# Decoder layer on eight cores: two column sums of the second norm placed elsewhere, and the last down unit loaded in two halves

### Which function is being tuned?

```python
n1 = modulate(rmsnorm(h, g_ffn1), sh1, sc1)
h = h + 0.5 * gt1 * swiglu(n1, w1_ffn1, w3_ffn1, w2_ffn1)
n = modulate(rmsnorm(h, g_mix), sh2, sc2)           # the second norm
proj = n @ w_in                                      # queries, keys, values, indexer
# stick-breaking attention y_sb and sparse attention y_d over the top 128 keys
h = h + gt2 * ((g_sb * (y_sb @ w_proj_sb) + g_d * (y_d @ w_proj_dsa)) @ w_out)
n3 = modulate(rmsnorm(h, g_ffn2), sh3, sc3)
h = h + 0.5 * gt3 * swiglu(n3, w1_ffn2, w3_ffn2, w2_ffn2)
```

### What was edited?

`norm_sum(0)` is issued after the third down tile of the second token half instead of the second. `norm_sum(1)` is issued between the first and second unit of the third query product, behind the turn. The last down unit's rows are laid out by output column halves, loaded by two transfers of 512 KB with a semaphore each, and the last products of each column half wait for their transfer alone.

```diff
@@ load(v), SyncE @@
-                if v in (V_XA, V_XB):
+                if v == V_END - 1:
+                    for c, done in enumerate((ring_in[slot], last_in)):
+                        at = slice(c * HALF_SLOT, (c + 1) * HALF_SLOT)
+                        sp_q.dma_start(ring[slot][:, at], stream[v - 2][:, at]).then_inc(done, 16)
+                elif v in (V_XA, V_XB):
@@ TensorE @@
-                    if th == 1 and o == 1:
+                    if th == 1 and o == 2:
                         norm_sum(0)
...
             group(V_QI, 4, 0, 0, n_own)
             group(V_QS, 4, 6, 0, n_own)
-            norm_sum(1)
             pe.wait_ge(staged, 1)
             turn(stage[:, 1, :], 3, 0, q_turned)
-            group(V_QD, 4, 0, 256, n_own)
+            group(V_QD, 4, 0, 256, n_own, None, {1: lambda: norm_sum(1)})
...
+            def tile_columns(w, c):
                 d = slice(c * HALF, (c + 1) * HALF)
+                return w[:, 0:S][:, d], w[:, S:2 * S][:, d]
...
                 hu = 2 * V_D + k
-                pe.wait_ge(*arrived(hu))
+                if k < KF - 2:
+                    pe.wait_ge(*arrived(hu))
...
             for c in range(2):
-                for k in (KF - 2, KF - 1):
-                    ins = down_half(c, k, raw_half(2 * V_D + k))
+                if c == 0:
+                    pe.wait_ge(*arrived(2 * V_D + KF - 2))
+                else:
+                    pe.wait_ge(last_in, 16)
+                w = raw_half(2 * V_D + KF - 2 + c)
+                for r in range(2):
+                    ins = down_half(c, KF - 2 + r, (w[:, r * S:r * S + HALF], w[:, r * S + HALF:(r + 1) * S]))
                 ins.then_inc(down_own, 1)
@@ host @@
-    down2 = np.asarray(w2_ffn2)[0].reshape(UP_PAIRS, 2, P, D)
+    down2 = np.asarray(w2_ffn2)[0].reshape(UP_PAIRS, 2, P, D).transpose(0, 2, 1, 3)
+    down2_last = down2[-1:].reshape(1, P, 2, 2, 2, HALF).transpose(0, 1, 4, 2, 3, 5).reshape(1, P, SLOT)
...
-        + [wide_units(up2_first), up2_pairs, down2.transpose(0, 2, 1, 3).reshape(UP_PAIRS, P, SLOT)], axis=0)
+        + [wide_units(up2_first), up2_pairs, down2[:-1].reshape(UP_PAIRS - 1, P, SLOT), down2_last], axis=0)
```

More of the change, by code:

```diff
@@ L275, in layer_kernel @@
         ring_in = [sem(f"ring_in{i}") for i in range(SLOTS - len(x_in))] + x_in
+        last_in = sem("last_in")
         hu_hi, hu_lo, w_used = sem("hu_hi"), sem("hu_lo"), sem("w_used")
@@ L1582, in down_half @@
             def down_half(c, k, w):
+                return own_pair(ps[:, 6 + c, 0:HALF], mid_own[:, k, :], w, k == 0, k == KF - 1)
+            def tile_columns(w, c):
                 d = slice(c * HALF, (c + 1) * HALF)
-                return own_pair(ps[:, 6 + c, 0:HALF], mid_own[:, k, :], (w[:, 0:S][:, d], w[:, S:2 * S][:, d]), k == 0,
-                                k == KF - 1)
+                return w[:, 0:S][:, d], w[:, S:2 * S][:, d]
             for k in range(KF):
@@ L1597, in _ @@
                     for c in range(2):
-                        ins = down_half(c, k, w)
+                        ins = down_half(c, k, tile_columns(w, c))
                     ins.then_inc(w_used, 1)
             for c in range(2):
-                for k in (KF - 2, KF - 1):
-                    ins = down_half(c, k, raw_half(2 * V_D + k))
+                if c == 0:
[5 more added lines that the diff above has]
+                    ins = down_half(c, KF - 2 + r, (w[:, r * S:r * S + HALF], w[:, r * S + HALF:(r + 1) * S]))
                 ins.then_inc(down_own, 1)
```

### What did one profiled run look like?

How to read it: one execution, slowest core, us unless ns; L and a number is a source line. 1 busy time by engine, 2 the same in 40 slices (tenths; PEclk the granted TensorE clock), 3 DMA queues, 4 the chain that set the end, 5 groups by cost and what they waited for, 6 DMA issues and landing times.

```text
span 574.6 us, 8176 instructions; the slowest of 8 cores (571.9 to 574.6 us)
## 1 busy us (share of the span) xinstructions
PE 555.6 (97%) x2995; PEld 435.5 (76%) x2995; DVE 315.0 (55%) x484; ACT 171.7 (30%) x229; POOL 31.8 (6%) x43
## 2 busy tenths in 40 slices
PE   3699999999999999999999999999999999999997
PEld 3588888888888888888888888896968897653354
DVE  2799777677677677653121122279948876241111
ACT  5333532322332232232121121345533244420000
POOL 2000000000000000000000000337400000000000
PEclk8599999999999999999999999999999999999999
DMA  6999656977977977954655545108776699999995
GB/s 170 284 335 340 210 202 211 301 246 242 304 245 252 304 232 264 302 169 150 220 177 198 202 156 202 74 0 250 265 219 240 213 292 311 330 335 348 333 327 184
DMA packets 24518, 138.49 MB, mean 241 GB/s; under 512 B 2848, under 2 KB 3104, under 8 KB 12320
## 3 DMA queue, kind: packets, MB, share of 16 engines
q1 hardware_dynamic: 24480, 137.99, 73.7%
HBM read 137.71 MB, written 0.26 MB: 240 GB/s over the span
## 4 chain that ended last, share of the span: by engine, by line
PE 84%; DMA 9%; SPq 3%; DVE 2%; issue 1%; ACT 1%; POOL 0%; DVEq 0%; ACTq 0%; POOLq 0%
PE ps L1158 19%; PE ps L1157 19%; PE ps L1159 19%; PE ps L1341 8%; DMA ring<-stream 6%; SPq L373 3%; PE ps L1220 2%; PE ps L1224 2%; PE ps L1219 2%; PE ps L1305 2%; PE ps L1307 2%; PE ps L1306 2%; DMA first_raw<-first_up 2%; DMA h<-xT 1%; PE ps L1213 1%
## 5 line engine op out<-in xcount | busy, mean ns | idle before, releaser
L808 DVE TENSOR_TENSOR w_lo<-raw,w_hi 128x2048 fp32r<-128x2048 f32 x29 | 66.5, 2293 | 115.7 <-ACT w_hi L553 115.7
L1157 PE MATMUL ps<-n_hi,w_hi 128*128 128x512 f32 x312 | 121.4, 389 | 0.0
L1158 PE MATMUL ps<-n_lo,w_hi 128*128 128x512 f32 x312 | 121.4, 389 | 0.0
L1159 PE MATMUL ps<-n_hi,w_lo 128*128 128x512 f32 x296 | 115.1, 389 | 0.0
L553 ACT ACTIVATE w_hi<-raw 128x2048 fp32r<-128x2048 f32 x29 | 55.4, 1911 | 80.5 <-PE ps L1159 80.2
L1157 PE MATMUL ps<-mid,w_hi 128*128 128x512 f32 (+1 forms) x200 | 72.9, 364 | 0.0
L1158 PE MATMUL ps<-mid,w_hi 128*128 128x512 f32 (+1 forms) x200 | 72.7, 364 | 0.0
L1159 PE MATMUL ps<-mid,w_lo 128*128 128x512 f32 (+1 forms) x200 | 72.7, 364 | 0.0
L768 DVE SCALAR_TENSOR_TENSOR ada_ring<-ada_ring,sc 128x1024 f32<-128x1024 f32 x56 | 66.5, 1221 | 3.9 <-DMA ada_ring<-ada_rest 3.3
L1157 PEld LDWEIGHTS ps<-n_hi,w_hi 128*128 128x128 f32 x312 | 58.6, 188 | 12.2
L1158 PEld LDWEIGHTS ps<-n_lo,w_hi 128*128 128x128 f32 x312 | 58.6, 188 | 12.2
(11 more groups left out here) (265 smaller groups left out, 696.5 us busy)
## 6 DMA issues: line engine op xcount, KB each, us to landing
ring<-stream SPq DMA_DIRECT2D x58, 1024.0 KB, 13.6
ada_ring<-ada_rest SPq DMA_DIRECT2D x56, 512.0 KB, 8.6
raw<-up SPq DMA_DIRECT2D x18, 1024.0 KB, 7.8
raw<-down SPq DMA_DIRECT2D x11, 1024.0 KB, 6.0
slab<-ada_head SPq DMA_DIRECT2D x8, 1024.0 KB, 21.2
first_raw<-first_up SPq DMA_DIRECT2D x8, 512.0 KB, 21.9
h<-xT SPq DMA_DIRECT2D x4, 512.0 KB, 8.8
ring<-xv SPq DMA_DIRECT2D x2, 912.0 KB, 5.6
```

The source lines that it names most:

```text
L808: v.tensor_tensor(w_lo[u % 2][:], raw[u % 2][:], w_hi[u % 2][:].bitcast(F32), ALU.subtract).then_inc(lo_done, 1)
L1157: pe.matmul(dst, whi, xhi, start=first, stop=False, skip_group_check=True)
L1158: pe.matmul(dst, whi, xlo, start=False, stop=False, skip_group_check=True)
L1159: return pe.matmul(dst, wlo, xhi, start=False, stop=last, skip_group_check=True)
```

### How long did it take before?

| what | value |
|---|---|
| median of 3 runs | 577.04 us (575.56 to 577.19) |
| the profiled execution's own time | 576.17 us |
| its span, slowest core | 574.6 us |
| spans of the eight cores | 571.9 to 574.6 us |
| TensorE busy | 555.6 us, 97% |
| VectorE, ScalarE, GpSimd busy | 315.0, 171.7, 31.8 us |
| read from memory | 137.71 MB, 240 GB/s over the span |
| chain that ended last | TensorE 84%, DMA 9%, SyncE's queue 3%, VectorE 2% |

### What did the forecast say?

TensorE, busy 97% of the span, was taken to bound the kernel almost everywhere. 0.8 us at the norm and 0.5 to 1.0 us at the end, overlapping, made 1.2 us: 575.8 us from 577.04, range 574.5 to 577.3 us.

### Faster or slower?

Change in run time: -0.21%.

| | before | after |
|---|---|---|
| median of 10 runs | 576.9 us | 575.22 us |
| ratio, after to before | | 0.9979 (95% interval 0.9970 to 0.9988) |
| profiled execution, its own time | 576.17 us | 575.17 us |
| its span, slowest core | 574.6 us | 573.6 us |
| TensorE busy | 555.6 us | 555.5 us |

The change makes the kernel 0.21% faster, 1.2 us by the ratio. The medians are 1.7 us apart, which is the far end of the ratio's interval. One of the ten executions of each kernel took much longer (622.81 and 640.37 us, the latter with a granted clock of 0.853 to 0.895 on four cores), and the ratio leaves them out. The work on TensorE is the same; what went are pauses.

A forecast was written before the change was run, and what follows sets the result against it.

The forecast's parts named there:

- The two sums give 0.5 and 0.3 us: Around the second norm: filling the first column sum's gap gives 0.5 us, moving the second sum 0.3 us, 0.8 us in all.
- the turn waiting for ScalarE's copy: Third query product: with the second sum moved, the staged product's turn may wait a little for ScalarE; no size given.
- Most of it is carried to the end: From the norm to the kernel's end: loads freed earlier start the full DMA stretch earlier, carrying most of the 0.8 us.
- The last unit's wait and half its products are hidden, 0.5 to 1.0 us: Last down product: the split gains about 1.0 us if loads set the end, 0.5 us if TensorE does.
- the way to the other side: Last load and index scores: 4 KB rows slow the last transfer, the later second norm makes VectorE late; then 578.0 us.
- the sum of 1.2 us: Whole kernel: the norm's gain and the last unit's gain overlap, as the last load may not move; together 1.2 us.
- the norm's term: Around the second norm: the two column sum moves together win 0.8 us.
- The second norm's later readiness: Second norm: ready some 0.4 us later, which its first user, several microseconds off, does not feel.

### Why was the prediction right in its sum and wrong in its terms?

**The main cause.** The second half's column sum no longer holds TensorE up. Before, TensorE stood idle for 0.77 us ahead of it, waiting for GpSimd's last addition of squares, while the third query product, which needs nothing of that sum, stood behind it in the program. Moving this one sum alone gave a ratio of 0.999 (0.9982 to 0.9999) and brought the first key product 0.50 us closer to the first column sum, of the 0.57 to 0.59 us that the whole change brings there. These 0.6 us are the half of the measured 1.2 us that the runs show. The other half was gained at the last down product or is spread of the measurement; which of the two is not shown (see what stays open).

**The two sums give 0.5 and 0.3 us.** I had said that one more down tile ahead of the first sum fills its gap and gives 0.5 us, and that the second sum, moved into the third query product, gives 0.3 us more. The two together gave 0.59 us, but the shares were wrong, and this is the step that failed. With the first sum moved alone the query products did start 0.24 to 0.40 us earlier (not 0.5 us), and all of it was waited for again: the wait ahead of the second sum grew from 0.77 us to as much as 1.15 us, and the ratio was 0.9999. The second sum cannot start before GpSimd's last addition, whose end was 16.3 us behind the first column sum in every version. The squares that it adds are made from VectorE's residual steps, which VectorE interleaves with the norm of the first half; the last of them started 14.2 us behind the first sum in every version, wherever TensorE stood. A gap ahead of a fixed date is worth nothing until the date itself is off TensorE's path; with both sums moved the first one adds 0.06 to 0.07 us (20.40 against 20.46 us). I had priced each gap from its own wait and added them. The small price that I did name, the turn waiting for ScalarE's copy, came as 0.29 us.

**Most of it is carried to the end.** It was carried whole: 154.72 us from the first key product to the last down product before, 154.71 us after, and a ratio of 0.999 with both sums moved and no split. My reason, that loads freed earlier start the full stretch of the DMA engines earlier, was not put to a test, and the profiles show no clear sign of it: 170 GB/s from 440 to 460 us after against 177 before, 333 against 325 from 480 to 500 us. They show that TensorE waited for no load in between.

**The last unit's wait and half its products are hidden, 0.5 to 1.0 us.** I had priced this at 1.0 us where the loads set the end, and at 0.5 us of waiting where TensorE does. The mechanism works where the last unit is late. With the last load made late on purpose, the time behind its landing fell from 3.26 to 2.29 us. But with two transfers of half the size the last landing came 0.3 to 1.2 us later than with one, core by core, which left 0.1 to 0.3 us. This cost I had named only as the way to the other side, and not in the sum. And on a chip where the unit is in time the split is worth nothing: alone it gave 1.0002 (0.9993 to 1.0011), with no wait for a load on any of eight cores. I had read the wait off the slowest core as if every core and every chip had it; in the same profile four of eight cores had none.

That the sum of 1.2 us came out is in part luck: the norm's term was 0.2 us too high, and the rest hung on a late last unit, which one chip showed on half of its cores and another on one core of 32.

**The second norm's later readiness** was felt nowhere: the second sum starts 0.5 us later behind the first (17.02 against 16.55 us), and the distance of the first key product and all that follows is as above. VectorE's reciprocal for that half started 0.18 us later (18.39 against 18.21 us behind the first sum).

**What stays open.** The whole change measured 1.2 us (0.7 to 1.7 us by the interval) on the chip of the first comparison, and the two sums alone 0.6 us (0.1 to 1.1 us) on another. The 0.6 us between them may be the split, but the intervals overlap, and no run compared the two on a chip where the unit came late, so this was not shown. The two profiles of the first chip do not settle it. Before, the slowest core lost 0.87 us in the last down product to late loads, and three more cores lost time there. After, the two slowest cores lost nothing, yet the split was not at work on them: the whole last unit had landed 1.4 and 0.5 us before its first use. On a third core of that profile it was at work: the second half landed at 568.9 us, 0.6 us after the unit's first use. Had the whole unit been complete only then, that core's last addition would have ended at about 572.1 us by my estimate (0.8 us later, the 0.6 us and the 0.2 us from landing to the first product), 0.5 us behind the slowest core's 571.5 us. One transfer may land sooner than the second of two, as the late loads showed, so this is an upper bound. How far the loads of the two profiles differ because of the split, and how far by chance, stays open too.

**A page that bears on it.** The Trainium skill, "DMA: Bandwidth & Descriptors", section "Anatomy of one DMA — SWDGE (gpsimd) path", puts about 2.0 us of fixed cost on a transfer that GpSimd issues, most of it at its completion. The lone 1 MB load, which SyncE issued, took 4.7 to 5.7 us from issue to landing on four cores; at the 341 GB/s that the DMA engines moved in the stretch from 500 to 535 us of the kernel before, a megabyte (1,048,576 bytes) takes 3.1 us, so by this estimate 1.6 to 2.6 us are left, which agrees in size.

### What carries over to other kernels?

Before pricing a gap, ask what sets the date of the next wait on the same engine: if that date hangs on another chain, filling the earlier gap only makes the later wait longer, and the two prices must not be added. Move the work that waits for the slow chain behind work that does not need it; here one such move was worth 0.50 us and the other 0.02 us alone. Read a wait for a load at the very end on every core and, where possible, on more than one chip, since it can be 0.5 us on some cores and nothing on others; and read when the load landed too, as that alone tells whether splitting it hid anything.

### What did the runs show of the hardware?

A 1 MB load that travelled alone took 4.7, 4.8, 5.5 and 5.7 us from issue to landing in one piece on four cores. In two halves issued one behind the other (0.80 us of SyncE's queue in place of 0.33 us) the second half landed 5.2, 5.8, 6.0 and 6.6 us after the first issue. When the last unit was complete varied by more than this change is worth: in the kernel before on the first chip four of eight cores lost 0.34 to 1.05 us in the last down product, and on the second chip one core of 32 lost 0.29 us, in four kernels.
